# One copy and one subtraction over both transpose banks in a differential-attention stage

**Trace summary.** One profiled execution on the slowest core, in us unless ns is written; L12 is line 12 of the kernel. 1 busy time (PEld: TensorE's weight loads), 2 busy tenths in 40 slices (PEclk: granted clock), 3 DMA queues, 4 the chain that ended last, 5 costly groups with the idle time before them and its releaser, 6 DMA issues. The chain is left out here.

```text
span 2831.4 us, 36390 instructions
## 1 busy us (share of the span) xinstructions
PE 2660.4 (94%) x13576; PEld 2223.1 (79%) x13576; DVE 1913.7 (68%) x2856; ACT 1365.8 (48%) x2362; POOL 556.7 (20%) x487
## 2 busy tenths in 40 slices
PE   7999998988989999999989989989889899999998
PEld 5887997676868887888779879977768688878887
DVE  6513987978697885445874149879776887764456
ACT  4313876976443332443543138769764433334343
POOL 2211624960100000000022215349501000000000
PEclk9999999998999999999999999989999999999999
DMA  6443775462234445766633346854523344467655
GB/s 182 122 148 112 230 208 151 62 168 54 82 101 159 154 145 185 255 215 200 200 80 96 130 134 201 236 145 66 142 68 83 111 153 148 149 218 243 215 202 167
DMA packets 334123, 432.99 MB, mean 153 GB/s; under 512 B 86263, under 2 KB 211963, under 8 KB 333693
## 3 DMA queue, kind: packets, MB, share of 16 engines
q1 hardware_dynamic: 333084, 429.10, 50.2%
q10 hardware_dynamic: 864, 1.57, 0.2%
HBM read 288.00 MB, written 140.86 MB: 151 GB/s over the span
## 5 line engine op out<-in xcount | busy, mean ns | idle before, releaser
L2238 PE MATMUL f_ps<-dn_g 128*128 128x512 f32 x2688 | 615.9, 391 | 12.1 <-DVE dn_g L2601 12.1
L2238 PEld LDWEIGHTS f_ps<-dn_g 128*128 128x128 f32 x2688 | 505.9, 189 | 120.0 <-DVE dn_g L2601 8.0
L2601 DVE TENSOR_TENSOR dn_g<-dn_raw,dn_g 128x2048 fp32r<-128x2048 f32 x112 | 256.4, 2291 | 259.0 <-ACT dn_g L2329 258.8
L2329 ACT ACTIVATE dn_g<-dn_raw 128x2048 fp32r<-128x2048 f32 x112 | 214.6, 1916 | 353.1 <-PE f_ps L2238 275.3
L2172 PE MATMUL f_ps<-hc_h,up_w_h 128*128 128x512 f32 x640 | 250.4, 391 | 8.9 <-DVE up_w_l L2567 5.0
L2172 PE MATMUL f_ps<-hc_h,up_w_l 128*128 128x512 f32 x640 | 249.1, 389 | 0.0
L2172 PE MATMUL f_ps<-hc_ld,up_w_h 128*128 128x512 f32 x512 | 200.6, 392 | 0.0
L1204 DVE TENSOR_REDUCE nmax_ab<-s_ps_ab 128x1 f32<-128x1024 f32 x128 | 156.5, 1223 | 63.4 <-PE s_ps_ab L1091 63.4
L1158 ACT ACTIVATE pt_h_ab<-t_ps_ab 128x512 fp32r<-128x512 f32 x256 | 139.5, 596 | 74.3 <-PE t_ps_ab L197 74.1
L1218 DVE TENSOR_TENSOR pt_l_ab<-t_ps_ab,pt_h_ab 128x512 fp32r<-128x512 f32 x256 | 163.6, 680 | 4.3 <-ACT pt_h_ab L1158 4.3
L1421 DVE CUSTOM_DVE_ANT_0 s_ps_c<-s_ps_c,distance 128x1024 f32<-128x1024 f32 x128 | 156.8, 1227 | 13.1 <-PE s_ps_c L1293 13.0
(11 more groups left out here) (323 smaller groups left out, 6315.8 us busy)
## 6 DMA issues: line engine op xcount, KB each, us to landing
act_blocks<-u_stage SPq DMA_DIRECT2D x32, 1792.0 KB, 6.6
dn_raw<-act_blocks SPq DMA_DIRECT2D x112, 512.0 KB, 3.9
mix<-in_w_down SPq DMA_DIRECT2D x128, 256.0 KB, 4.0
down_sums<-mix SPq DMA_DIRECT2D x128, 256.0 KB, 2.8
up_raw<-in_w_up SPq DMA_DIRECT2D x32, 1024.0 KB, 5.7
dn_raw<-down_sums SPq DMA_DIRECT2D x64, 512.0 KB, 4.8
dn_raw<-in_w_down SPq DMA_DIRECT2D x48, 512.0 KB, 4.9
w_raw<-in_w_in SPq DMA_DIRECT2D x16, 512.0 KB, 4.2
```

What stands on the lines that cost most here:

```text
L2238: last = nc.tensor.matmul(f_ps[:, bank0[pi] + i, :], lhs[:, down_slot[n % 4], 0, q, i * P:(i + 1) * P], rhs[:, down_slot[n % 4], 1, q, :], ...
L2329: nc.scalar.activation(g_h[:, down_slot[n % 4]], dn_raw[:, n % 3], ACT.Copy).then_inc(S["d_hi"], 1)
L2601: nc.vector.tensor_tensor(g_l[:, down_slot[n % 4]], dn_raw[:, n % 3], g_h[:, down_slot[n % 4]], ALU.subtract) \
```

**Timings so far.**

| what | value |
|---|---|
| time, median of 3 (lowest to highest) | 2831.27 us (2830.33 to 2832.45) |
| time of the profiled execution | 2833.17 us |
| its span in the trace | 2831.4 us |
| granted TensorE clock, mean over the span | 0.975 of full speed |
| PE busy (matmul) | 2660.4 us, 94% |
| DVE (VectorE) busy | 1913.7 us, 68% |
| ACT (ScalarE) busy | 1365.8 us, 48% |
| POOL (GpSimd) busy | 556.7 us, 20% |
| C's `high` on ACT | 128 operations, first and last start 494.9 and 2018.0 us |

**Computes.**

```python
sc = jnp.einsum('bhmqd,bhmsd->bhmqs', qb, k, preferred_element_type=f32) * scale + bias
p = jax.nn.softmax(sc, axis=-1)
a = (p[:, :, 0] - lam * p[:, :, 1]).astype(v.dtype)
o = jnp.einsum('bhqs,bhsd->bqhd', a, v)
```

**Patch.** Before, `turn`, `high` and `low` each ran, and counted, once for each bank: TensorE could turn into the first bank as soon as the previous item's low part of that bank was done. Now there is one count for an item. `high` and `low` are one operation over 1024 columns each, the copy for both banks comes ahead of the item's first exponential in ScalarE's list, and `turn` waits once, for the previous item's whole low part, before its eight transposes.

```diff
-                def turned(b):
-                    return t_ps[:, b, :].rearrange("p (k n) -> p k n", k=NT // 2)
+                turned = t_ps[:, :, :].rearrange("p b (k n) -> p (b k) n", k=NT // 2)
...
-                    def turn(n, b):
-                        if b == 0:
-                            pe.wait_ge(S["combined"], n + 1)
+                    def turn(n):
+                        pe.wait_ge(S["combined"], n + 1)
                         if n >= 1:
-                            pe.wait_ge(S["pt_lo"], 2 * n + b - 1)
-                        transposes(pe, t_ps[:, b, :], lambda k: first[:, n % 3, (4 * b + k) * P:(4 * b + k + 1) * P], 4) \
-                            .then_inc(S["ptr_done"], 1)
+                            pe.wait_ge(S["pt_lo"], n)
+                        for b in range(2):
+                            last = transposes(pe, t_ps[:, b, :],
+                                              lambda k: first[:, n % 3, (4 * b + k) * P:(4 * b + k + 1) * P], 4)
+                        last.then_inc(S["ptr_done"], 1)
...
-                    def high(n, b):
-                        if b == 0 and n % 2 == 0 and n >= 4:
+                    def high(n):
+                        if n % 2 == 0 and n >= 4:
                             act.wait_ge(S["pv_done"], n // 2 - 1)
-                        act.wait_ge(S["ptr_done"], 2 * n + b + 1)
-                        nc.scalar.activation(pt_h[place(n, b)], turned(b), ACT.Copy).then_inc(S["pt_hi"], 1)
+                        act.wait_ge(S["ptr_done"], n + 1)
+                        nc.scalar.activation(pt_h[place(n)], turned, ACT.Copy).then_inc(S["pt_hi"], 1)
...
                         if 0 <= n - TURN_LAG < n_all:
-                            high(n - TURN_LAG, 0)
+                            high(n - TURN_LAG)
                         if n + 1 < n_all:
                             exponential(n + 1, 0)
-                        if 0 <= n - TURN_LAG < n_all:
-                            high(n - TURN_LAG, 1)
                         if n + 1 < n_all:
                             exponential(n + 1, 1)
                             scale_sum(n + 1)
...
-                    def low(n, b):
-                        dve.wait_ge(S["pt_hi"], 2 * n + b + 1)
-                        nc.vector.tensor_tensor(pt_l[place(n, b)], turned(b), pt_h[place(n, b)], ALU.subtract) \
+                    def low(n):
+                        dve.wait_ge(S["pt_hi"], n + 1)
+                        nc.vector.tensor_tensor(pt_l[place(n)], turned, pt_h[place(n)], ALU.subtract) \
                             .then_inc(S["pt_lo"], 1)
```

More of the change, by code:

```diff
@@ L1273, in _, with place @@
                     fetch(sp)
-                def turned(b):
-                    return t_ps[:, b, :].rearrange("p (k n) -> p k n", k=NT // 2)
-                def place(n, b):
-                    return (slice(None), n // 2 % 2, slice(b * NT // 2, (b + 1) * NT // 2),
-                            slice(n % 2 * P, (n % 2 + 1) * P))
+                turned = t_ps[:, :, :].rearrange("p b (k n) -> p (b k) n", k=NT // 2)
+                def place(n):
+                    return (slice(None), n // 2 % 2, slice(0, NT), slice(n % 2 * P, (n % 2 + 1) * P))
                 @block.tensor
@@ L1295, in scores @@
                         last.then_inc(S["scores_done"], 1)
-                    def turn(n, b):
-                        if b == 0:
-                            pe.wait_ge(S["combined"], n + 1)
+                    def turn(n):
+                        pe.wait_ge(S["combined"], n + 1)
                         if n >= 1:
-                            pe.wait_ge(S["pt_lo"], 2 * n + b - 1)
-                        transposes(pe, t_ps[:, b, :], lambda k: first[:, n % 3, (4 * b + k) * P:(4 * b + k + 1) * P], 4) \
-                            .then_inc(S["ptr_done"], 1)
+                            pe.wait_ge(S["pt_lo"], n)
[3 more added lines that the diff above has]
+                        last.then_inc(S["ptr_done"], 1)
                     def values(g, half):
                         if half == 0:
-                            pe.wait_ge(S["pt_lo"], 4 * g + 4)
+                            pe.wait_ge(S["pt_lo"], 2 * g + 2)
                             if g >= 1:
@@ L1333, in _ @@
                         if 0 <= n - TURN_LAG < n_all:
-                            turn(n - TURN_LAG, 0)
-                            turn(n - TURN_LAG, 1)
+                            turn(n - TURN_LAG)
                         if n + 1 < n_all:
@@ L1349, in exponential @@
                         if r == 0 and n >= 3:
-                            act.wait_ge(S["ptr_done"], 2 * (n - 2))
+                            act.wait_ge(S["ptr_done"], n - 2)
                         if r == 1 and n >= 2:
@@ L1460, in _ @@
                         if 0 <= n - TURN_LAG < n_all:
-                            low(n - TURN_LAG, 0)
-                            low(n - TURN_LAG, 1)
+                            low(n - TURN_LAG)
                         s = n - VALUE_LAG
```

**Predicted.** The prediction took stage C's loop of waits (transposes, second score map, maximum, low part), 3.65 us an item, as the bound. 64 items times 0.52 us, 33 us, less some 5 us, gave 2859 us, range 2845 to 2874.

**Effect.** Change in run time: +0.89%.

The kernel after takes 2857.99 us, the median of four runs (2851.71 to 2859.67), against 2831.86 us before: ratio 1.0089, 95% interval 1.0072 to 1.0107, or 26.1 us more.

What follows compares the result with a forecast made beforehand.

Steps and rivals of the forecast that it cites:

- the early release of a turn bank: Stage C: transposes no longer start after the first bank's low part but wait for one over 1024 columns, estimated 1.2 us.
- The size of the step, 0.52 us an item: Stage C's loop: last step, low part to transposes, grows from 0.80 to about 1.32 us, the loop from 3.65 to 4.17.
- What the larger operation saves: VectorE in stage C: one operation less saves under 0.1 us, which no longer counts.
- The credit of 5 us for divisions and stage ends: Stage C: some 5 us taken off for the division after each head and the stage's ends, where VectorE's slack hides work.
- The second loop: Stage C: transposes, whole copy, first exponential, scores, transposes; about 4.1 us, so nothing shortens the first loop by going round it.
- the other side: Stage C: VectorE's own list sets the period; smaller overhead gives back up to 0.07 us an item, about 2827 us; faster 0.05.

**Why the prediction held, and which of its terms were off.**

The prediction was slower, 2859 us (2845 to 2874); measured were 2858.0. Its reasoning: one item runs round a loop of four steps (transposes, second score map, maximum, low part, next transposes), of exactly the 3.65 us that an item took; the change makes the transposes wait for the low part of both banks, and the loop longer.

**The main cause is as forecast: the early release of a turn bank is gone.** In the trace after, the transposes start 0.12 us behind the end of the whole low part, and the loop takes 4.08 us. With nothing changed but that wait, the transposes held until both banks' low parts were done, the old kernel took 2857.97 us, the whole slowdown, and its loop 4.14 us. With the copy over both banks alone and banks still released one by one, it took 2836.33 us, against 2830.38 for the old kernel beside it.

**The size of the step, 0.52 us an item, was too large: it measured 0.43.** The prediction changed only the step from low part to transposes, which did become 1.34 us where it had 1.32, and kept the 0.94 us from transposes to scores (0.92 from weight load to weight load). That stretch held a second wait: the transposes into the second bank stood behind the second low part. Before, in one item whose transposes start at 562.61 us, with the fourth and the fifth of the eight weight loads taken singly from the timeline:

```profile
561.81 1.28 DVE L1432 TENSOR_TENSOR pt_l_c<-t_ps_c,pt_h_c 128x512 fp32r<-128x512 f32 x2
...
562.89 0.14 PEld L197 LDWEIGHTS t_ps_c<-ident,first_c 128*128 128x128 f32 x1
...
563.14 0.14 PEld L197 LDWEIGHTS t_ps_c<-ident,first_c 128*128 128x128 f32 x1
...
563.53 0.30 PEld L1293 LDWEIGHTS s_ps_c<-c_k_s,c_q_s 128*128 128x128 f32 x2
```

The fifth starts 0.25 us behind the fourth, where the others are about 0.1 us apart: the pair of low parts ends at 563.09. The scores follow 0.39 us behind the fifth: four transposes later, not eight. Eight without a wait between take 0.82 us, as in the trace after and with the one wait changed, so four take about 0.41. From the start of the low part to the scores, before took 1.72 us and after takes 2.16. So what was lost is the overlap of the first bank's four transposes with the second bank's low part, some 0.41 us.

**What the larger operation saves was rightly called under 0.1 us.** The two low parts hold VectorE for 1.20 us from start to the next maximum (561.81 to 563.01), the single one for 1.13 (560.99 to 562.12 in the run with both copies ahead of the exponential). With VectorE waiting for scores it buys only what it takes from the loop, 4.14 to 4.08.

**The credit of 5 us for divisions and stage ends was too large, which made up for the step.** The forecast had 64 items of 0.52 us, 33 us, less 5. With 62 steps (31 from item to item in each layer) of 0.43 us, 26.7 us were to be expected inside C, and C grew by 26.8: nothing is left over. So two errors of 5 to 7 us cancelled, and that the forecast came within some 2 us of the growth is in part luck. There is a gain at a division, three of them in a layer's steady part. GpSimd's addition, a marker of the item, on the timeline, before:

```profile
565.75 2.40 POOL L1404 TENSOR_TENSOR first_c<-first_c,second_c 128x1024 f32<-128x1024 f32 x1
570.17 2.39 POOL L1404 TENSOR_TENSOR first_c<-first_c,second_c 128x1024 f32<-128x1024 f32 x1
573.83 2.39 POOL L1404 TENSOR_TENSOR first_c<-first_c,second_c 128x1024 f32<-128x1024 f32 x1
...
607.49 2.37 POOL L1404 TENSOR_TENSOR first_c<-first_c,second_c 128x1024 f32<-128x1024 f32 x1
```

After:

```profile
572.03 2.37 POOL L1399 TENSOR_TENSOR first_c<-first_c,second_c 128x1024 f32<-128x1024 f32 x1
576.74 2.38 POOL L1399 TENSOR_TENSOR first_c<-first_c,second_c 128x1024 f32<-128x1024 f32 x1
580.40 2.38 POOL L1399 TENSOR_TENSOR first_c<-first_c,second_c 128x1024 f32<-128x1024 f32 x1
...
616.91 2.35 POOL L1399 TENSOR_TENSOR first_c<-first_c,second_c 128x1024 f32<-128x1024 f32 x1
```

The two steps at a division took 8.08 us before and take 8.37 after, 0.29 more where two plain steps cost 0.86 more: 0.57 us back at each of six divisions, 3.4 us. But the stage's end takes it back: from the last addition's start to the last transposes 3.1 us pass before (607.49 to 610.6) and 5.7 after (616.91 to 622.6), 5.2 us more in the two layers. The rest lies in the first and last items. The credit was given for both; only the divisions earned it.

**The second loop (transposes, whole copy, first exponential, scores, transposes) was put at about 4.1 us; it measured 3.87** in an item where it stood alone, with the copy over both banks as the only change, and that kernel was 6.0 us over before. After, it lies under the loop of 4.08. Whoever reads the table of waits alone would blame it: TensorE's wait for the first exponential doubles from 8.2 to 16.9 us. With the whole copy alone it is 16.8 us in a kernel that is 22 us quicker. The length of a wait alone doesn't say what it costs: after, TensorE still idles 0.42 to 0.48 us between those scores and the transposes behind them, which wait for the low part.

**The two halves of the change depend on each other.** With the low part over both banks and the copies left as they were, one on either side of the exponential, the kernel took 2869.08 us, because the low part then waits for the late second copy (loop 4.28 us). Moving that copy ahead, still one for each bank, brought it to 2852.43. So the early place of the second copy, not its being one operation with the first, keeps the whole low part from costing more. The copy over both banks in that place costs 6 us by itself; how much of this is the place and how much the size was not separated.

On the other side stood a VectorE that is busy for 39.91 of 40 us, for which fewer, larger operations should help, with about 2827 us. The Trainium skill, "Perfetto Trace Analysis", section "Optimizing Scalar/DVE Operations", says both: grouping "can improve throughput if the engine is saturated", and where the engine isn't saturated but causes gaps on other engines, "breaking up instructions may allow work to be completed sooner". By the share of 39.91 the first applied before, and the measurement went the other way: VectorE's list and the loop of waits had the same 3.65 us, and grouping shortened the list by 0.07 us and lengthened the loop by 0.43. After, VectorE is busy for 36.22 of 40 us and the second applies: the kernel before, with two low parts and a release for each, is 26.1 us faster.

**What to carry to other kernels.**

Before two operations on two buffers are made one, look at who waits for the first of them: one count for both takes from the producer what it did while the second was being read. Add up the steps of one item round the loop, from start to start in the timeline, and compare that with the period; a busy share near 100% doesn't say that the engine's list alone sets it. Look inside a step for a second wait (here in the middle of eight transposes) before the step is carried over to the new kernel.

**What the runs showed that was not expected.**

VectorE to TensorE took 0.11 to 0.12 us from the end of a low part to the first weight load of the transposes that it released, in every kernel here (565.13 to 565.25 after); into the second bank before, in the middle of the eight, it was 0.05 (563.09 to 563.14). With these and the operations' lengths a loop could be forecast closely where its waits were known: 4.14 us expected and 4.14 measured with the one wait changed. With the low part alone over both banks 4.08 was expected and 4.28 measured, as the wait for the late copy had been left out. The total is less steady than the loop: two kernels with C at 130.5 and 130.4 us a layer have medians 5.6 us apart.
